# Summing the gathered v rows with TensorE matmuls instead of VectorE multiply-adds

### What does this kernel compute?

```python
def peer_experts(n, idx, gates, u_table, v_table):
    def block(args):
        xb, ib, gb = args
        ue = jnp.take(u_table, ib, axis=0)
        a = jax.nn.gelu(jnp.einsum('td,thkd->thk', xb, ue), approximate=False)
        a = a * gb.astype(xb.dtype)
        ve = jnp.take(v_table, ib, axis=0)
        return jnp.einsum('thk,thkd->td', a, ve)
    ...
def reference(...):
    ...
        idx, gates = peer_retrieve(n, peer_w_query[l], peer_sub_keys[l])
        h = h + peer_experts(n, idx, gates, peer_u[l], peer_v[l]).reshape(Bn, S, D)
    return rmsnorm(h, g_final)
```

### What was edited?

All 64 v tiles are summed by TensorE in two PSUM banks. For each pair of heads VectorE writes 16 tiles `foldc` (fold_m times the coefficients, 128x64 each), in one 128x1024 operation. A row of 2048 columns is cut in four: columns 0 to 1023 go to partitions 0 to 63 of the two banks, columns 1024 to 2047 to partitions 64 to 127, so each v tile takes four matmuls of 512 columns with 64 output partitions each. The residual goes into the banks by transposes of `h`, and its path through `acc` (four evictions and a memset) falls away. The final norm works on 128 partitions, and its sum of squares is added over the two halves by TensorE.

```diff
-    acc = at("acc", [P, D], F32, r_mem + 8 * KB)
-    out_sq = at("out_sq", [P, D], F32, r_mem + 16 * KB)
+    res = at("res", [P, 2, COLS], F32, r_mem)
+    foldc = at("foldc", [P, PAIRS, TOPK, TOK], F32, r_mem + 8 * KB)
+    out_sq = at("out_sq", [P, 2, COLS], F32, r_mem + 28 * KB)
     keyf = at("keyf", [P, 2 * PH, NK], F32, r_mem + 16 * KB)
-    gfin = at("gfin", [P, D], F32, r_mem + 24 * KB)
+    gfin = at("gfin", [P, 2, COLS], F32, r_mem + 24 * KB)
...
-            for c in range(2):
-                cols = slice(c * 2 * COLS, (c + 1) * 2 * COLS)
-
-                sp.wait_ge((od_ok, oa_ok)[c], 2)
-                sp.dma_start(out[:, cols], acc[0:TOK, cols]).then_inc(o_st, 16)
-            sp.wait_ge(o_st, 32)
+            sp.wait_ge(od_ok, 1)
+            sp.wait_ge(oa_ok, 1)
+            sp.dma_start(out[:, 0:2 * COLS], res[0:TOK].rearrange("p b n -> p (b n)")).then_inc(o_st, 16)
+            sp.wait_ge(o_st, 16)
+            sp.wait_ge(o_st1, 16)
...
-                cols = slice(c % 4 * COLS, c % 4 * COLS + COLS)
-                if c < 4:
-                    act.activation(n3[:, cols], ps_x[2][:, :], ACT.Copy, scale=rst[:, R_N3:R_N3 + 1]).then_inc(tm_ok, 1)
-                else:
-                    act.activation(acc[0:TOK, cols], ps_x[2][0:TOK, :], ACT.Copy).then_inc(tm_ok, 1)
+                cols = slice(c * COLS, c * COLS + COLS)
+                act.activation(n3[:, cols], ps_x[2][:, :], ACT.Copy, scale=rst[:, R_N3:R_N3 + 1]).then_inc(tm_ok, 1)
...
-                if 0 <= u - (L_O + 9) < 8:
+                if 0 <= u - (L_O + 9) < 4:
...
-                    for c in range(4):
-                        act.wait_ge(gfin_ps, c + 1)
-                        act.activation(gfin[0:TOK, c * COLS:(c + 1) * COLS], (ps_g + ps_t)[c][0:TOK, :], ACT.Copy).then_inc(gfin_ok, 1)
+                    for b in range(2):
+                        act.wait_ge(gfin_ps, b + 1)
+                        act.activation(gfin[:, b], ps_t[b][:, :], ACT.Copy).then_inc(gfin_ok, 1)
 
             act.activation(fsum[:, 6:7], cst[:, C_ONE:C_ONE + 1], ACT.Sqrt)
-            for c in range(4):
-
-                act.wait_ge(fin_ps, c + 1)
-                act.activation(out_sq[0:TOK, c * COLS:(c + 1) * COLS], (ps_g + ps_t)[c][0:TOK, :], ACT.Square,
-                               accum_out=fsum[0:TOK, c:c + 1]).then_inc(fsq_ok, 1)
+            for b in range(2):
+                act.wait_ge(fin_ps, b + 1)
+                act.activation(out_sq[:, b], ps_g[b][:, :], ACT.Square, accum_out=fsum[:, b:b + 1]).then_inc(fsq_ok, 1)
             act.wait_ge(ms_ok, 6)
-            act.activation(rst[0:TOK, R_FIN:R_FIN + 1], rst[0:TOK, R_FIN:R_FIN + 1], ACT.Sqrt).then_inc(rt_ok, 1)
+            act.activation(rst[:, R_FIN:R_FIN + 1], rst[:, R_FIN:R_FIN + 1], ACT.Sqrt).then_inc(rt_ok, 1)
             act.wait_ge(r_ok, 6)
-            for c in range(2, 4):
-                cols = slice(c * COLS, (c + 1) * COLS)
-                act.activation(acc[0:TOK, cols], acc[0:TOK, cols], ACT.Copy,
-                               scale=rst[0:TOK, R_FIN:R_FIN + 1]).then_inc(oa_ok, 1)
+            act.wait_ge(fg_ok, 2)
+            act.activation(res[:, 1], res[:, 1], ACT.Copy, scale=rst[:, R_FIN:R_FIN + 1]).then_inc(oa_ok, 1)
+            act.wait_ge(oa_ok, 1)
+            act.wait_ge(od_ok, 1)
+            act.dma_start(out[:, 2 * COLS:4 * COLS], res[TOK:P].rearrange("p b n -> p (b n)")).then_inc(o_st1, 16)
...
-                if u == L_O + 8:
-                    dve.wait_ge(z_ps, 8)
-                    dve.memset(acc[TOK:P, :], 0.0).then_inc(acc_init, 1)
...
                 link(dve.scalar_tensor_tensor(coef[:, i], coef[:, i], gsum[:, 2, i:i + 1], gate[:, i], ALU.mult, ALU.mult))
-
-
-            dve.wait_ge(tm_ok, 8)
+                dve.tensor_tensor(foldc[:, i], fold_m.rearrange("p (k t) -> p k t", k=1).to_broadcast([P, TOPK, TOK]),
+                                  coef[:, i].rearrange("p (k t) -> p k t", t=1).to_broadcast([P, TOPK, TOK]),
+                                  ALU.mult).then_inc(foldc_ok, 1)
+
+
+            dve.wait_ge(tm_ok, 4)
             for n in range(TILES):
                 i, k = n // TOPK, n % TOPK
                 dve.wait_ge(rows_in[n % SLOTS], 16 * (n // SLOTS + 1))
@@ -803,47 +797,19 @@
                 if i < 2 and k in (1, 4, 7):
                     (best_keys, best_pairs, expert_numbers)[k // 3](2 + i)
 
-            dve.wait_ge(acc_init, 1)
-            for n in range(TILES):
-                i, k = n // TOPK, n % TOPK
-                m = TILES + n
-                dve.wait_ge(rows_in[m % SLOTS], 16 * (m // SLOTS + 1))
-                rows = slot[m % SLOTS]
-                if n:
-                    dve.wait_ge(add_ok, n)
-                if n < TILES - HELPED:
-                    dve.scalar_tensor_tensor(acc[:, :], rows, coef[:, i, k:k + 1], acc[:, :],
-                                             ALU.mult, ALU.add).then_inc(add_ok, 1)
-                else:
-                    second = slice(2 * COLS, D)
-                    dve.scalar_tensor_tensor(acc[:, second], rows[:, second], coef[:, i, k:k + 1], acc[:, second],
-                                             ALU.mult, ALU.add).then_inc(add_ok, 1)
-                if n == 12:
-                    coefficients(PAIRS - 1)
-                if n == TILES - HELPED - 4:
-
-                    for x in range(HELPED):
-                        k = TOPK - HELPED + x
-                        ins = dve.tensor_scalar(foldc[:, x], fold_m, coef[:, PAIRS - 1, k:k + 1], None, ALU.mult)
-                    ins.then_inc(foldc_ok, 1)
-
-            dve.wait_ge(gfin_ok, 4)
-            for c in range(4):
-                cols = slice(c * COLS, (c + 1) * COLS)
-
-                dve.wait_ge(fsq_ok, c + 1)
-                if c == 3:
-                    link(dve.tensor_reduce(fsum[0:TOK, 4:5], fsum[0:TOK, 0:4], AX, ALU.add))
-                    mean(rst[0:TOK, R_FIN:R_FIN + 1], fsum[0:TOK, 4:5], D)
-                dve.tensor_tensor(acc[0:TOK, cols], (ps_g + ps_t)[c][0:TOK, :], gfin[0:TOK, cols], ALU.mult).then_inc(fg_ok, 1)
-            dve.wait_ge(fg_ok, 4)
-            dve.wait_ge(rt_ok, 6)
-            dve.reciprocal(rst[0:TOK, R_FIN:R_FIN + 1], rst[0:TOK, R_FIN:R_FIN + 1]).then_inc(r_ok, 1)
+            coefficients(PAIRS - 1)
+
+            dve.wait_ge(gfin_ok, 2)
+            for b in range(2):
+
+                dve.wait_ge(fsq_ok, b + 1)
+                dve.tensor_tensor(res[:, b], ps_g[b][:, :], gfin[:, b], ALU.mult).then_inc(fg_ok, 1)
+            dve.wait_ge(fss_ps, 1)
+            mean(rst[:, R_FIN:R_FIN + 1], ps_x[0][:, 0:1], D)
+            inverse(6, rst[:, R_FIN:R_FIN + 1])
             dve.wait_ge(r_ok, 6)
-            for c in range(2):
-                cols = slice(c * COLS, (c + 1) * COLS)
-                dve.tensor_scalar(acc[0:TOK, cols], acc[0:TOK, cols], rst[0:TOK, R_FIN:R_FIN + 1], None,
-                                  ALU.mult).then_inc(od_ok, 1)
+            dve.wait_ge(fg_ok, 2)
+            dve.tensor_scalar(res[:, 0], res[:, 0], rst[:, R_FIN:R_FIN + 1], None, ALU.mult).then_inc(od_ok, 1)
 
 
         @block.tensor
@@ -955,11 +921,8 @@
                 if c:
                     pe.wait_ge(tm_ok, c)
                 for n in range(4):
-                    k = 4 * (c % 4) + n
-                    if c < 4:
-                        ins = pe.transpose(ps_x[2][:, n * P:(n + 1) * P], hgd[:, k].rearrange("p a t -> p (a t)"), ident)
-                    else:
-                        ins = pe.transpose(ps_x[2][0:TOK, n * P:(n + 1) * P], h[:, k], ident)
+                    k = 4 * c + n
+                    ins = pe.transpose(ps_x[2][:, n * P:(n + 1) * P], hgd[:, k].rearrange("p a t -> p (a t)"), ident)
                 ins.then_inc(tm_ps, 1)
 
             def key_scores(i):
@@ -1034,33 +997,45 @@
                 for i in range(PAIRS):
                     if u == L_QY[i] + 3:
                         key_scores(i)
-                if 0 <= u - (L_O + 7) < 8:
+                if 0 <= u - (L_O + 7) < 4:
                     token_major(u - (L_O + 7))
 
             pe.wait_ge(gfin_in, 16)
-            for c in range(4):
-                pe.matmul((ps_g + ps_t)[c][0:TOK, :], ones[0:1, 0:TOK], g_row[0:1, c * COLS:(c + 1) * COLS],
-                          start=True, stop=True).then_inc(gfin_ps, 1)
-
-            bank = ps_g + ps_t
-            pe.wait_ge(gfin_ok, 4)
-            pe.wait_ge(add_ok, TILES - HELPED)
-            for c in range(2):
-                pe.matmul(bank[c][0:TOK, :], fold_m, acc[:, c * COLS:(c + 1) * COLS], start=True, stop=False)
-            pe.wait_ge(foldc_ok, 1)
-            for x in range(HELPED):
-                n = 2 * TILES - HELPED + x
-                pe.wait_ge(rows_in[n % SLOTS], 16 * (n // SLOTS + 1))
-                for c in range(2):
-                    ins = pe.matmul(bank[c][0:TOK, :], foldc[:, x], slot[n % SLOTS][:, c * COLS:(c + 1) * COLS],
```

(49 more changed lines are left out.)

### What does the profiler show before the change?

How to read it: one execution, slowest core, us unless ns; L and a number is a source line. 1 busy time by engine, 2 the same in 40 slices (tenths; PEclk the granted TensorE clock), 3 DMA queues, 4 the chain that set the end, 5 groups by cost and what they waited for, 6 DMA issues and landing times.

```text
span 838.7 us, 5570 instructions; the slowest of 8 cores (833.9 to 839.2 us)
## 1 busy us (share of the span) xinstructions
PE 395.5 (47%) x1828; PEld 306.0 (36%) x1828; DVE 675.2 (81%) x640; ACT 315.5 (38%) x311; POOL 506.5 (60%) x258
## 2 busy tenths in 40 slices
PE   2889878787999998777546500000000000000025
PEld 2767766675888786665434200000000000000001
DVE  3679789977977789898958999999777777777774
ACT  4676666587858677565633211011000000000002
POOL 3495787758756569868487575788423348538300
PEclk9899988999999999799968555555555555555558
DMA  8999999999999599999479999999999999999994
GB/s 249 325 333 342 338 341 333 343 339 345 338 340 331 214 307 317 339 344 328 163 244 315 297 334 341 341 343 333 338 337 343 345 334 341 336 335 339 342 340 151
DMA packets 37487, 267.13 MB, mean 319 GB/s; under 512 B 4177, under 2 KB 4305, under 8 KB 5329
## 3 DMA queue, kind: packets, MB, share of 16 engines
q1 hardware_dynamic: 19026, 132.55, 47.3%
q0 software_dynamic: 18432, 134.23, 47.3%
HBM read 266.24 MB, written 0.52 MB: 318 GB/s over the span
## 4 chain that ended last, share of the span: by engine, by line
DVE 34%; DMA 32%; PE 15%; POOL 10%; issue 5%; ACT 4%; SPq 0%; ACTq 0%; POOLq 0%; DVEq 0%
DMA raw_slots<-peer_v,idx 21%; DVE w_lo L534 16%; DMA w_raw<-weights 8%; DVE raw_slots L798 5%; POOL raw_slots L307 4%; DMA raw_slots<-peer_u,idx 4%; PE ps_g L888 4%; PE ps_g L889 3%; ACT w_hi L340 3%; POOL z_slots L307 3%; DVE z_slots L798 2%; POOL w_lo L285 2%; DVE sq L559 2%; PE ps_x L949 2%; PE ps_t L899 2%
## 5 line engine op out<-in xcount | busy, mean ns | idle before, releaser
L285 POOL TENSOR_TENSOR w_lo<-w_raw,w_hi 128x512 fp32r<-128x512 f32 (+1 forms) x120 | 291.4, 2445 | 117.5 <-ACT w_hi L340 117.2
L534 DVE TENSOR_TENSOR w_lo<-w_raw,w_hi 128x1536 fp32r<-128x1536 f32 (+1 forms) x120 | 263.7, 2214 | 53.5 <-ACT w_hi L340 52.7
L340 ACT ACTIVATE w_hi<-w_raw 128x2048 fp32r<-128x2048 f32 x120 | 227.1, 1909 | 28.3 <-DMA w_raw<-weights 16.1
L888 PE MATMUL ps_g<-w_hi,op 128*128 128x512 f32 x352 | 157.7, 448 | 65.0 <-DVE w_lo L534 35.1
L1049 PE MATMUL ps_g<-acc,cst 128*64 128x512 f32 x4 | 3.6, 1067 | 339.0 <-DVE acc L815 339.0
L889 PE MATMUL ps_g<-w_lo,op 128*128 128x512 f32 x352 | 147.6, 419 | 0.0
L1049 PEld LDWEIGHTS ps_g<-acc,cst 128*64 128x64 f32 x4 | 0.7, 216 | 341.9 <-issue 341.9
L815 DVE SCALAR_TENSOR_TENSOR acc<-raw_slots,coef,acc 128x2048 f32<-128x2048 f32 x40 | 94.1, 2353 | 28.4 <-DMA raw_slots<-peer_v,idx 28.3
L307 POOL DMA_INDIRECT raw_slots<-peer_v,idx x44 | 65.1, 1479 | 72.0 <-DVE acc L815 51.5
L888 PEld LDWEIGHTS ps_g<-w_hi,op 128*128 128x128 f32 x352 | 72.2, 205 | 95.2 <-DVE w_lo L534 31.6
L307 POOL DMA_INDIRECT raw_slots<-peer_u,idx x40 | 69.5, 1736 | 44.4 <-DVE raw_slots L798 15.6
(11 more groups left out here) (176 smaller groups left out, 586.9 us busy)
## 6 DMA issues: line engine op xcount, KB each, us to landing
w_raw<-weights SPq DMA_DIRECT2D x120, 1024.0 KB, 15.5
memf<-mem_f SPq DMA_DIRECT2D x1, 2048.0 KB, 23.9
x_fm<-x_win SPq DMA_DIRECT2D x4, 256.0 KB, 12.7
poolw<-pool_w SPq DMA_DIRECT2D x1, 1024.0 KB, 28.4
keyf<-keys SPq DMA_DIRECT2D x1, 1024.0 KB, 11.6
raw_slots<-peer_v,idx POOLq DMA_INDIRECT x44, 34.1
raw_slots<-peer_u,idx POOLq DMA_INDIRECT x40, 16.2
out<-acc SPq DMA_DIRECT2D x2, 256.0 KB, 3.3
```

The lines of the kernel that those rows point to most:

```text
L285: pool.tensor_tensor(w_lo[:, u % SPLIT, d:], w_raw[:, u % RAW, d:], w_hi[:, u % SPLIT, d:].bitcast(F32), ALU.subtract).then_inc(lop_ok, 1)
L340: act.activation(w_hi[:, u % SPLIT], w_raw[:, u % RAW], ACT.Copy).then_inc(hi_ok, 1)
L534: dve.tensor_tensor(w_lo[:, u % SPLIT, 0:d], w_raw[:, u % RAW, 0:d], w_hi[:, u % SPLIT, 0:d].bitcast(F32), ALU.subtract).then_inc(lod_ok, 1)
L888: pe.matmul(bank[:, :], a, wh, start=first, stop=False)
```

### How long did it take before?

| | |
|---|---|
| median of 3 runs (lowest to highest) | 842.95 us (839.19 to 845.0) |
| profiled execution: time of its slowest core, core 5 (its span) | 839.2 us |
| spans of the 8 cores in it | 833.9 to 839.2 us |
| VectorE busy | 678.2 us (81%) |
| GpSimd busy | 493.6 us (59%) |
| TensorE matmuls busy | 395.3 us (47%) |
| ScalarE busy | 315.6 us (38%) |
| moved by DMA | 267.13 MB, mean 318 GB/s |
| 64 v tiles, `L815` (58 whole) and `L819` (6 halves) | in the last 206 us |

### What did the forecast say?

Transfers were taken to bound the kernel where the change acts; 842.95 us less 2 us ahead of the gathers and 1 us at the end gave about 839.5 us, range 833 to 852.

### What happened to the run time?

Run time went down by 0.65%.

The changed kernel takes 836.94 us (median of 20 runs), the kernel before 842.28 us in the runs beside it: ratio 0.9935, 95% interval 0.9913 to 0.9956. In a later repetition it was 0.9959 (0.9932 to 0.9986), 838.78 against 840.61 us. So it is faster by 2 to 5 us, although VectorE lost 149 us of work. By such means the kernel before takes 835.0 us in the repetition and the changed one 830.6 us: 4.4 us less.

What follows compares the result with a forecast made beforehand.

Steps and rivals of the forecast that it cites:

- The v stage is bound by the transfers: In the v stage: DMA busy 0.99 at 338 GB/s, 3.09 us a tile; taking additions off VectorE brings nothing by itself.
- The four matmuls of a tile overlap in pairs: In TensorE's v sum: matmuls writing partitions 0 to 63 and 64 to 127 overlap, 1.8 us a tile at full clock.
- TensorE's clock rises once it works without a break: In the v stage: at clock 0.50 a tile needs 3.6 us, above 3.09, so TensorE stays busy and its clock rises.
- The four coefficient products cost nothing: On VectorE: the products take about 1.1 us each and fall where it has slack.
- The work dropped ahead of the gathers: Ahead of the expert numbers: the 1.76 us memset, four evictions and sixteen transposes go, gaining about 2 us.
- The end, "1 us or so": After the last row lands: the second pair of matmuls goes and a small partition sum comes, gaining about 1 us.
- the second pass: After the last v row lands: the second pair of matmuls goes, 1.73 us.
- a new sum over partitions: After the last v row lands: a small added sum, costing about 0.6 us.

### Why was the prediction right?

It said 839.5 us, 3.5 us less than the time before, by a gain at each end of the stretch and none from VectorE's freed time (its two terms, 2 and 1 us, add up to 3 us; the rest is rounding). Measured were 836.94 us and a gain of 5.3 us; in the repetition it was 1.8 us by the medians (ratio 0.9959) and 4.4 us by the means over cores. The main cause of the outcome, little time for 149 us less of VectorE's work, is that the transfers bound the stage of the v rows: 3.10 us a tile after, 3.09 before. Direction and place were right, and both terms of the sum were sized too small.

- **The v stage is bound by the transfers, so the freed VectorE brings nothing: right.** The DMA share was 0.99 before and after. With VectorE's additions put back beside TensorE's sum the ratio was 0.9963, against 0.9959 for the change itself timed beside it, and the means over cores were 830.9 and 830.6 us.
- **The four matmuls of a tile overlap in pairs: right.** A tile takes 1.96 us; with all of them in one half of the output partitions it took 3.44 us, and the kernel 867.5 us (ratio 1.025). The Trainium skill ("TensorE: Matmul & The Clock Gate", Part 3 on packing small matmuls) says that matmuls in different column groups run at the same time; the trace agrees, at 1.96 against 3.44 us.
- **TensorE's clock rises once it works without a break: right.** It stands at 0.50 (1.2 GHz) when the first v rows land. On core 5 it was 0.50 from 629 to 633 us, with TensorE busy throughout, and 0.91 over the next 4 us; from 640 to 680 us it was 1.00 (2.4 GHz) on core 6, although TensorE was busy only 25.4 of those 40 us. At first TensorE was behind the transfers for two tiles on one core and three on another (16 and 24 instructions without a pause); after that it waited for rows again.
- **The four coefficient products cost nothing: right as far as the traces show.** One took 1.22 us, where 1.1 us were estimated. Two of them stand where VectorE had no idle time, at 535 and 572 us on core 5. But with all the dropped work put back, so that the products are the main difference left ahead of the v rows, the first v row followed the first expert numbers by 212.2 us (mean of eight cores), and in the kernel before by 212.3 us.
- **The work dropped ahead of the gathers, 2 us: sized too small.** The memset alone held the first expert numbers back by 2.34 us, since it also lengthened the operation behind it. The transposes and evictions add about 0.9 us up to the last expert numbers. With all of it put back the mean over cores rose by 3.3 us, with the memset alone by 2.4 us.
- **The end, "1 us or so": the term that was most wrong.** It measured 2.1 us (11.0 to 8.9 us from the start on the last tile to the end of the span). The sum was 1.73 us for the second pass less 0.6 us for a new sum over partitions. On core 5 the pass gave 1.69 us. The new sum took 0.41 us, but cost only 0.07 us, as work that stood in the same place went with the change. Another 0.6 us was left out of the sum: behind the reciprocal ScalarE scales one piece instead of two, and two engines issue the two stores at the same moment, 827.91 and 827.96 us. Which of the two gives how much no run separates.

The measured terms add up to 2.34 + 0.9 + 2.1 = 5.3 us. That this is just the first measurement's gain is in part luck: by the means over cores the gain is 4.4 us in the repetition, and the kernel with all the dropped work put back is 1.4 us faster than the kernel before, where the end alone would make it 2.1 us. The difference of 0.7 to 0.9 us stays open; the distance from the first expert numbers to the last v row varies by over 2 us between the cores of one run.

### What carries over to other kernels?

When an engine is freed in a stage whose transfers run at a share of 0.99, look for the gain at the stage's two ends: in what stands before the first transfer can be issued, and in what follows the last landing. Before moving a sum to an engine, work out its time per tile against the transfers' (here 3.10 us): 1.96 us is free, 3.44 us costs 2.5% of the kernel, and here only the placement of the output halves decides between them. To compare runs, take distances between two marks on one core, as absolute times drift with what came earlier.

### What was not expected of the hardware?

With VectorE's additions beside TensorE's sum, GpSimd's instruction that issues a gather of v rows took 2.65 us in the median on core 1, where it took 0.94 us in the kernel before (core 5) and in the changed one. It cost nothing, as the transfers set the pace. Why it is longer there and not in the kernel before, where VectorE does the same additions, stays open.

A memset of 64x2048 took 1.76 us itself, and the 128x1024 subtraction behind it 3.33 us (407.35 to 410.68 us) instead of 2.44 us (404.22 to 406.66 us). GpSimd subtracts at the same time. On core 5 of the changed kernel, GpSimd's subtraction and a later one of VectorE's with GpSimd idle:

```profile
402.22 3.37 POOL L283 TENSOR_TENSOR w_lo<-w_raw,w_hi 128x1024 fp32r<-128x1024 f32 x1
...
409.56 1.23 DVE L528 TENSOR_TENSOR w_lo<-w_raw,w_hi 128x1024 fp32r<-128x1024 f32 x1
```

and GpSimd's with the memset put back:

```profile
407.21 2.39 POOL L284 TENSOR_TENSOR w_lo<-w_raw,w_hi 128x1024 fp32r<-128x1024 f32 x1
```

VectorE's operation takes 1.23 us alone. When it starts behind one of GpSimd's it ends about 1.1 us after that one's end: 406.66 against 405.59 us, and 410.68 against 409.60 us. So its length goes by how much of GpSimd's operation is left when it starts, and an operation put ahead of it, here the memset, can cost more or less than its own time. No run isolated this; it is a reading of the rows.
